# Squares of turned chunks on GpSimd and TensorE, decays in three steps, and gate and norm squares beside the inverse's levels, in the odd layer of a two-block model

## The diff under test

- The squared norms of queries and keys are no longer made by 32 ScalarE squares with accumulation behind chunk 15. For each of the 16 chunks GpSimd squares the turned silu output, and TensorE sums it over the partitions by two matmuls with a constant column of 0.25, into two spare columns of the bank that the chunk is turned back into; VectorE copies them out. One reciprocal root then serves both token tiles.
- The norms' application (`delta_unit`) and the decays' columns go beside the chunks 16 to 23.
- The decays are made in three stages with steps between them, and their two small loads are issued earlier.
- The gate's silu, before the core in two pieces of 1024 columns, comes in four pieces of 512 columns, one beside each of the first four levels of the first half's inverse. The squares of the output norm of heads 0 to 3 come beside the second half's levels, those of heads 4 to 7 ahead of the norm as before; the norm of heads 0 to 3 is applied behind the second half's values instead of its turns.
- The inverse's first level is made ahead of a step of the product and of the masks.
- The loads into the staging buffer wait for the last chunks to be turned back instead of the last silu.

```diff
--- before.py
+++ after.py
@@ -65,6 +65,7 @@
     put("fold", (i[:, None] % 32 == np.arange(2 * N_CMP)[None, :]))
     rows = np.arange(T).reshape(TT, P).T
     put("row_seen", (rows >= CMP_LEN - 1).astype(np.float32))
+    put("quarter", np.full((P, 32), 0.25))
     t, s = i[:, None] % 64, i[None, 0:64]
     put("eye64", t == s)
     for lv in range(N_LEVELS - 1):
@@ -774,7 +775,10 @@
 
         def core():
             yield from self.delta_core()
+            for tt in range(TT):
+                self.add("norm_squares", h=4, tt=tt)
             self.add("delta_norm", h=4)
+            yield 1
             yield from self.delta_out()
 
         fill(core(), self.product("od_out_a", "B", range(8), "evac_stage"))
@@ -784,6 +788,7 @@
         self.add("end")
 
     def rg_lru(self):
+        self.add("rates_load")
         self.add("rg_decay")
         yield
@@ -833,6 +838,10 @@
             t = self.at["delta_silu", n] = self.tanh()
             self.add("delta_squash", n=n, u=self.at["delta_turn", n], t=t)
 
+        def square(n):
+            if n < 16:
+                self.add("delta_square", n=n)
+
         def back(n):
             u = self.at["delta_back", n] = self.use(2 + n % 2)
             self.add("delta_back", n=n, u=u)
@@ -843,27 +852,31 @@
         while self.landed("od_d", 4096, 4112) is None:
             yield
         self.add("delta_decay", u=self.use(3))
-        for _ in range(6):
-            yield
-        self.add("delta_cols", u=self.use(3))
+        for _ in range(2):
+            yield
+        self.add("delta_rates")
+        for _ in range(2):
+            yield
+        self.add("delta_sums")
         yield
-        for n0, n1 in ((0, 16), (16, 24)):
-            yield from staggered(range(n0, n1), [turn, conv, squash, None, None, back, keep],
-                                 until=lambda n: self.landed("od_d", n * P, (n + 1) * P))
-            if n0:
-                break
+
+        def units():
+            self.add("delta_cols", u=self.use(3))
+            self.add("delta_rstd")
+            yield
             for tt in range(TT):
-                self.add("delta_squares", tt=tt)
-                yield
-                self.add("delta_rstd", tt=tt)
                 for h in (0, 8):
+                    self.add("delta_unit", tt=tt, h=h)
                     yield
-                    self.add("delta_unit", tt=tt, h=h)
-        while self.landed("od_d", 3072, 4096) is None:
-            yield
-        for tt in range(TT):
-            self.add("delta_gate", tt=tt, t=self.tanh())
-            yield
+
+        stages = [turn, conv, squash, square, None, back, keep]
+        ready = lambda n: self.landed("od_d", n * P, (n + 1) * P)
+        yield from staggered(range(16), stages, until=ready)
+        unit = units()
+        for _ in staggered(range(16, 24), stages, until=ready):
+            next(unit, None)
+            yield
+        run(unit)
 
     def delta_core(self):
         for q in range(2):
@@ -871,8 +884,6 @@
                 b = 2 * (i % 2)
                 self.add("core_turn", q=q, i=i, b=b, u=(self.use(b), self.use(b + 1)))
             self.at["core_turn", q] = tuple(self.uses)
-            if q:
-                self.add("delta_norm", h=0)
             yield 1
             for tt in range(TT):
                 u = self.at["decay", tt] = (self.use(2 * tt), self.use(2 * tt + 1))
@@ -882,6 +893,8 @@
                 u = self.at["keys", tt] = (self.use(2 * tt), self.use(2 * tt + 1))
                 self.at["core_keys", q, tt] = u[0]
                 self.add("core_keys", q=q, tt=tt, u=u, u_decay=self.at["decay", tt])
+            for tt in range(TT):
+                self.add("core_level", q=q, tt=tt)
             yield 1
             for lv in (1, 2):
                 for tt in range(TT):
@@ -905,6 +918,10 @@
                     u = (self.use(2 * tt), self.use(2 * tt + 1))
                     self.add("core_grow", q=q, lv=lv, tt=tt, u=u, grown=grown[tt])
                     grown[tt] = self.uses[2 * tt + 1]
+                if q == 0 and lv <= 4:
+                    self.add("delta_gate", tt=lv % 2, h=(lv - 1) // 2 * 4, t=self.tanh())
+                elif q and lv <= 2:
+                    self.add("norm_squares", h=0, tt=lv - 1)
                 yield
             for tt in range(TT):
                 self.add("core_bridge", q=q, tt=tt, u=self.use(2 * tt))
@@ -915,6 +932,8 @@
             self.at["core_inverse", q] = self.uses[2]
             u = (self.use(0), self.use(1))
             self.add("core_values", q=q, u=u)
+            if q:
+                self.add("delta_norm", h=0)
             yield 1
             u = self.at["core_state", q] = (self.use(0), self.use(1))
             self.add("core_state", q=q, u=u)
...
@@ -1056,6 +1075,10 @@
             return b[:, 0:P], b[:, P:3 * P]
         b = self.view(U_AT if m < 4 else U_AT2, HEADS, T)[:, h, :]
         return b[:, 0:P][:, ::-1], b[:, ::-1]
+
+    def squared(self, n):
+
+        return self.view(OD_T + (5 + n % 2) * T, T)
 
     def mlstm_rows_of(self, h):
@@ -1483,6 +1506,11 @@
         x, b = k.view(OD_T + n % 3 * T, T), 2 + n % 2
         e.wait_ge(s["silu_made"], order.at["delta_silu", n] + 1)
         free(b, u)
+        if n < 16:
+            e.wait_ge(s["delta_squares"], n + 1)
+            for tt in range(TT):
+                pe.matmul(k.bank[b][:, T + tt:T + tt + 1], k.squared(n)[:, tt * P:(tt + 1) * P],
+                          k.c("quarter", P, 0, 1), start=True, stop=True)
         turn(b, [x[:, tt * P:(tt + 1) * P] for tt in range(TT)])
 
     def core_turn(q, i, b, u):
@@ -1948,9 +1976,12 @@
             s["rg_hi_made"], 1)
 
     def delta_decay(u):
-        beta, zab, log = k.stat[:, 96:112].rearrange("p (t h) -> p t h", t=TT), k.view(OD_Z, TT, 1040), k.stat[0:8, 200:201]
+        beta, zab = k.stat[:, 96:112].rearrange("p (t h) -> p t h", t=TT), k.view(OD_Z, TT, 1040)
         projected("od_d", 4096, 4112)
         act.activation(beta, zab[:, :, 1032:1040], ACT.Tanh, scale=0.5).then_inc(s["beta_tanh"], 1)
+
+    def delta_rates():
+        log = k.stat[0:8, 200:201]
         log1p_exp(k.view(OD_F + 2 * T, T, rows=8), "rate_min", "rate_log")
         a.wait_ge(s["rates_landed"], 32)
         act.activation(log, log, ACT.Exp).then_inc(s["rates_exp"], 1)
@@ -1974,27 +2005,19 @@
     def delta_keep(n, u):
         b = 2 + n % 2
         filled(b, u)
+        if n < 16:
+            a.wait_ge(s["delta_squared"], n + 1)
         act.activation(k.view(OD_Q, TT, 3072)[:, :, n * P:(n + 1) * P], by_tokens(k.bank[b][:, 0:T]), ACT.Copy,
                        scale=0.5).then_inc(k.bank_read[b], 1)
 
-    def delta_squares(tt):
-        x, junk = k.view(OD_Q, TT, 3072), k.view(OD_T + 1536, P)
-        st = k.stat[:, 64:96].rearrange("p (t h) -> p t h", t=TT)
-        for n in (14, 15):
-            a.wait_ge(k.bank_read[2 + n % 2], order.at["delta_back", n] + 1)
-        for h in range(16):
-            a.wait_ge(s["delta_squared"], 16 * tt + h)
-            act.activation(junk, x[:, tt, h * P:(h + 1) * P], ACT.Square,
-                           accum_out=st[:, tt, h:h + 1]).then_inc(s["delta_squared"], 1)
-
-    def delta_rstd(tt):
-        st = k.stat[:, 64 + 16 * tt:80 + 16 * tt]
-        a.wait_ge(s["delta_mean"], tt + 1)
+    def delta_rstd():
+        st = k.stat[:, 64:96]
+        a.wait_ge(s["delta_mean"], 1)
         act.activation(st, st, ACT.Sqrt).then_inc(s["delta_root"], 1)
 
-    def delta_gate(tt, t):
+    def delta_gate(tt, h, t):
         projected("od_d", 3072, 4096)
-        tanh_half(k.view(OD_T, 1024), k.view(OD_Z, TT, 1040)[:, tt, 0:1024], t)
+        tanh_half(k.view(OD_F + 384, 512), k.view(OD_Z, TT, 1040)[:, tt, h * P:(h + 4) * P], t)
 
     def core_turn(q, i, b, u):
         filled(b + 1, u[1])
@@ -2033,14 +2056,17 @@
         filled(2, u[0])
         act.activation(k.core(q, 1)[1], heads4(k.bank[2][:, :]), ACT.Copy).then_inc(k.bank_read[2], 1)
 
-    def delta_norm(h):
+    def norm_squares(h, tt):
         x, junk = k.view(OD_Q, TT, 3072), k.view(OD_F + T, P)
         st = k.stat[:, 64 + 2 * h:72 + 2 * h]
         a.wait_ge(k.bank_read[0], order.at["core_last", h // 4] + 1)
-        for n in range(8):
-            tt, at = n // 4, 2048 + (h + n % 4) * P
+        for n in range(4 * tt, 4 * tt + 4):
+            at = 2048 + (h + n % 4) * P
             a.wait_ge(s["norm_squared"], 2 * h + n)
             act.activation(junk, x[:, tt, at:at + P], ACT.Square, accum_out=st[:, n:n + 1]).then_inc(s["norm_squared"], 1)
+
+    def delta_norm(h):
+        st = k.stat[:, 64 + 2 * h:72 + 2 * h]
         a.wait_ge(s["norm_mean"], h // 4 + 1)
         act.activation(st, st, ACT.Sqrt).then_inc(s["norm_root"], 1)
...
@@ -2259,10 +2285,16 @@
         wait.wait_ge(*chain.done())
 
     def softplus(out, x, tmp, sign, ready, done):
+        softplus_begin(out, x, tmp, sign, ready)
+        softplus_end(out, tmp, done)
+
+    def softplus_begin(out, x, tmp, sign, ready):
```

(72 more changed lines are left out.)

## What the kernel has to compute

```python
def odd_layer(x, norm_g, w_in, ...):
    proj = rmsnorm_2(x, norm_g) @ w_in
    xc, zc, qd, kd, vd, zd, a_pre, b_pre = split_cols(proj, OD_SIZES)
    xconv = causal_dwconv(xc, conv_c_w) + conv_c_b
    yc = rg_lru(xconv, gate_w, gate_b, lam) * jax.nn.silu(zc)
    qkv = jax.nn.silu(causal_dwconv(jnp.concatenate([qd, kd, vd], axis=-1), conv_d_w))
    q, k, v = jnp.split(qkv, 3, axis=-1)
    q = l2norm(q.reshape(b, s, H_D, HD_D))      # 8 heads of 128
    k = l2norm(k.reshape(b, s, H_D, HD_D))
    beta = jax.nn.sigmoid(b_pre)
    g = -jnp.exp(a_log) * jax.nn.softplus(a_pre + dt_bias)
    od = gated_delta_chunkwise(q, k, v, beta, g)
    yd = rmsnorm_2(od, onorm_g).reshape(b, s, W_D) * jax.nn.silu(zd)
    return jnp.concatenate([yc, yd], axis=-1) @ w_out
def l2norm(x):
    return x * lax.rsqrt(jnp.sum(x * x, axis=-1, keepdims=True) + EPS)
def gated_delta_chunkwise(q, k, v, beta, g):    # chunks of 64 tokens
    ...
    t_inv = triangular_solve(eye + a_mat, eye, lower=True, unit_diagonal=True)
    u = t_inv @ (vc * bc);  w = t_inv @ (kbeta * exp(decay))
    ...                                          # then a scan over the chunks
```

## Where the time went without the edit

| | before |
|---|---|
| time, median of 3 | 2260.34 us (2260.05 to 2261.81) |
| profiled execution, its own time | 2256.55 us |
| its span in the profile | 2254.9 us |
| TensorE matmul busy | 2172.3 us, 96% |
| VectorE busy | 1264.6 us, 56% |
| ScalarE busy | 1105.1 us, 49% |
| GpSimd busy | 149.6 us, 7% |

### Profiler output for the unedited kernel

The page is one execution under the profiler, slowest core; times in us unless marked ns, Lnnn a source line. Parts: engine busy times, 40 slices in busy tenths (PEclk is TensorE's granted clock), DMA queues, the critical chain, the costliest instruction groups (busy, mean ns, idle before and its releaser), DMA issues.

```text
span 2254.9 us, 28986 instructions
## 1 busy us (share of the span) xinstructions
PE 2172.3 (96%) x11637; PEld 1846.0 (82%) x11637; DVE 1264.6 (56%) x1835; ACT 1105.1 (49%) x1781; POOL 149.6 (7%) x150
## 2 busy tenths in 40 slices
PE   8999989999999999999999999999999999988989
PEld 6789878878888888888887888889988888877877
DVE  5454555575445555555556444655467557866555
ACT  5443445564443444444445445554455556665423
POOL 1001020001000000000000000000002000001231
PEclk9999999999999999999999999999999999999999
DMA  7645545455556566565655666655557645544225
GB/s 231 199 145 160 160 131 187 165 168 182 191 187 196 186 190 189 187 193 187 205 195 183 202 190 179 208 146 141 174 181 230 220 141 158 169 138 148 66 77 196
DMA packets 202470, 393.53 MB, mean 175 GB/s; under 512 B 12753, under 2 KB 51929, under 8 KB 200928
## 3 DMA queue, kind: packets, MB, share of 16 engines
q1 hardware_dynamic: 194896, 361.66, 52.2%
q0 software_dynamic: 7264, 29.95, 3.8%
q10 hardware_dynamic: 176, 0.07, 0.0%
HBM read 383.17 MB, written 8.45 MB: 174 GB/s over the span
## 4 chain that ended last, share of the span: by engine, by line
PE 89%; DVE 5%; ACT 4%; issue 1%; DMA 1%; POOL 0%; ACTq 0%; DVEq 0%
PE gemm L1158 26%; PE gemm L1160 26%; PE gemm L1159 26%; PE bank L1141 4%; DVE w_lo L2091 1%; ACT w_hi L1674 1%; PE bank L1236 1%; ACT arena L1987 1%; PE bank L1551 1%; PE bank L1263 0%; PE bank L1262 0%; PE bank L1541 0%; PE bank L1261 0%; PE bank L1557 0%; DMA w_raw<-in_w_in 0%
## 5 line engine op out<-in xcount | busy, mean ns | idle before, releaser
L2091 DVE TENSOR_TENSOR w_lo<-w_raw,w_hi 128x1024 fp32r<-128x1024 f32 (+5 forms) x712 | 870.9, 1228 | 726.6 <-ACT w_hi L1674 725.8
L1674 ACT ACTIVATE w_hi<-w_raw 128x1024 fp32r<-128x1024 f32 (+5 forms) x712 | 726.8, 1025 | 651.6 <-PE gemm L1160 606.2
L1158 PE MATMUL gemm<-w_hi,xA_hi 128*128 128x512 f32 (+6 forms) x1952 | 764.6, 392 | 11.6 <-DVE w_lo L2091 9.4
L1160 PE MATMUL gemm<-w_hi,xA_lo 128*128 128x512 f32 (+6 forms) x1952 | 745.4, 382 | 0.0
L1159 PE MATMUL gemm<-w_lo,xA_hi 128*128 128x512 f32 (+6 forms) x1952 | 745.2, 382 | 0.0
L1158 PEld LDWEIGHTS gemm<-w_hi,xA_hi 128*128 128x128 f32 x1952 | 372.0, 191 | 73.3 <-DVE w_lo L2091 12.7
L1160 PEld LDWEIGHTS gemm<-w_hi,xA_lo 128*128 128x128 f32 x1952 | 370.9, 190 | 61.0
L1159 PEld LDWEIGHTS gemm<-w_lo,xA_hi 128*128 128x128 f32 x1952 | 372.1, 191 | 55.9
L1158 PE MATMUL gemm<-w_hi,xB_hi 128*128 128x512 f32 x896 | 355.1, 396 | 0.0
L1160 PE MATMUL gemm<-w_hi,xB_lo 128*128 128x512 f32 x896 | 350.1, 391 | 0.0
L1159 PE MATMUL gemm<-w_lo,xB_hi 128*128 128x512 f32 x896 | 349.5, 390 | 0.0
(11 more groups left out here) (341 smaller groups left out, 1230.5 us busy)
## 6 DMA issues: line engine op xcount, KB each, us to landing
w_raw<-in_w_up SPq DMA_DIRECT2D x128, 512.0 KB, 3.7
w_raw<-in_w_down SPq DMA_DIRECT2D x128, 512.0 KB, 4.0
w_raw<-in_ev_w_in SPq DMA_DIRECT2D x112, 512.0 KB, 3.6
w_raw<-in_w_in SPq DMA_DIRECT2D x64, 512.0 KB, 3.8
w_raw<-in_od_w_in SPq DMA_DIRECT2D x64, 458.0 KB, 3.7
w_raw<-in_w_out SPq DMA_DIRECT2D x32, 512.0 KB, 3.8
w_raw<-in_ev_w_out SPq DMA_DIRECT2D x32, 512.0 KB, 4.2
w_raw<-in_od_w_in SPq DMA_DIRECT2D x32, 512.0 KB, 4.3
```

The source lines that it names most:

```text
L1158: pe.matmul(out, xh, hi, start=(k0 + j == 0), stop=False)
L1160: t = pe.matmul(out, xl, hi, start=False, stop=(k0 + j == nk - 1))
L1674: act.activation(k.w_hi[:, j % SPLIT_SLOTS, 0:GRAN * w], piece, ACT.Copy).then_inc(s["w_hi_made"], 1)
L2091: dve.tensor_tensor(k.w_lo[:, slot, cols], k.raw[:, j % RAW_SLOTS, cols], k.w_hi[:, slot, cols].bitcast(F32), ALU.subtract).then_inc(s["w_ ...
```

## On the chip

The kernel needs nearly the same time, 0.35% less.

The changed kernel takes 2252.01 us (median of 8, 2247.3 to 2253.0) against 2260.02 us for the kernel before (median of 8). The ratio is 0.9965, 95% interval 0.9954 to 0.9975: 8 us faster.

The account below looks back on a forecast made before the run. TensorE was taken to bound the kernel, its waits and the clock lost behind them to be winnable. 15 us of waits + 5 clock - 6 weight loads - 1 copies = 13 us faster: 2247 us, between 2237 and 2257.

Parts of the forecast that it names:

- The gate's term: Before the turned queries: the 4.5 us TensorE wait is the gate's tanh and silu, which leave this place; 4 us won.
- Squares and decays: Squares leave ScalarE's way: 4 of the 5.9 us wait for low halves won; 3.8 us decay wait ends: 3 us.
- The way to the other side: Turning back waits for GpSimd's squares, VectorE slowed: 6 + 6 us cost against some 4 won, 2268 us; slower: 0.08.
- The added matmuls: Sums of squares on TensorE: 32 full weight loads for one column each, at 191 ns, cost 6.1 us.
- The inverse's first level: Made right behind the keys, before the masks: 4 of 7.9 us won; in the second half GpSimd's masks end last.
- 5 us of clock: Fewer TensorE waits keep the granted clock from staying low for a while: 5 us more won, an estimate.
- 7 us of costs: Added work: 6 us of TensorE weight loads, and 1 us for VectorE's small copies and ScalarE's wait for them.

## Review

### Why the prediction was right in time and wrong in most of its terms

**The main cause.** The kernel became 8 us faster because the gate's tanh and silu left the space between the input projection and the delta rule's core: that stretch fell from 12.81 to 4.99 us, and all other stretches together stayed as long as they were. Two runs close this from both sides: with the gate alone put back the changed kernel took as long as the kernel before (ratio 0.9998), and with the gate alone moved in the kernel before it was as fast as the whole change (0.9968 against 0.9965). The rest of the change is worth 0.7 us by these ratios, give or take some 4 us (an estimate from their intervals). Both runs moved the staging loads together with the gate. That is not the cause: the loads were issued at 2064.5 us before and at 2058.3 us after, what they bring is first read some 50 us later, and no engine waited for them in either kernel. In that space the next thing on TensorE is to turn queries and keys, and VectorE and ScalarE must read those banks. Before the change they were busy with four steps of 1024 columns, one waiting for the other:

```profile
2057.74 1.04 PE L1141 MATMUL bank<-const,arena 128*128 128x128 f32 x8
...
2059.28 1.06 ACT L1855 ACTIVATE arena<-arena 128x1024 f32<-128x1024 f32 x1
2060.37 1.23 DVE L2416 SCALAR_TENSOR_TENSOR arena<-arena 128x1024 f32<-128x1024 f32 x1 [2.33 <-ACT arena L1855]
2061.63 1.06 ACT L1855 ACTIVATE arena<-arena 128x1024 f32<-128x1024 f32 x1 [1.29 <-DVE arena L2416]
...
2062.72 1.22 DVE L2416 SCALAR_TENSOR_TENSOR arena<-arena 128x1024 f32<-128x1024 f32 x1 [1.12 <-ACT arena L1855]
2063.86 0.75 DVE L2426 TENSOR_SCALAR arena<-bank 128x256 f32<-128x256 f32 x2
...
2064.34 1.97 PE L1141 MATMUL bank<-const,arena 128*128 128x128 f32 x8 [4.45 <-DVE arena L2426]
```

These are lines of the timeline of the kernel before: start, duration, engine, line, and in brackets the idle time ahead. L1141 are the turns, L1855 and L2416 the gate's tanh and silu, L2426 VectorE's reading of a turned bank. TensorE stood 4.45 us until VectorE had read the first one.

**The gate's term was too small.** The prediction gave 4 us for the gate leaving its place and counted the clock apart, as 5 us over all. The stretch fell by 7.8 us. Of these 4.8 us are waits (4.5 + 0.7 before, 0.4 after). The other 3 us go with the clock: it was 0.73 in this stretch before and 1.00 after, so TensorE ran part of the time at 1.2 instead of 2.4 GHz, behind that very wait. Eight matmul instructions of the turns took 1.97 us behind the wait and 1.04 us ahead of it. The Trainium skill, TensorE: Matmul & The Clock Gate, "What's actually happening", has the engine at 1.2 GHz after idle time and at 2.4 GHz when busy; by that rule the trace agrees, with 0.73 behind a wait of 4.45 us and 1.00 without it.

**Squares and decays: 7 us taken back on paper, none in fact.** The prediction took back 4 us of TensorE's waits for weight splits, since the squares left ScalarE, and 3 us of its wait for the decays. Both waits did shrink (5.9 to 2.6 us, 3.8 us to none), and the stage in which they lie stayed at 222.6 and 222.7 us. TensorE's waits there sum to 16.0 us before and 14.7 us after: those for evacuations grew from 1.3 to 4.9 us and those for convolved chunks from 5.0 to 7.2 us. That is the step that failed: it read each wait as time to be had, and the stage gave none of it. That TensorE, ScalarE and VectorE pass chunks round in one fixed order, and that the next link ends the wait where one link is eased, fits the rows but is argued, not shown. The clock did rise in this stage, from 0.96 to 0.99, and TensorE's busy time still grew from 206.5 to 207.9 us; with the sums of squares left out it was 204.1 us.

**The way to the other side did not come.** The prediction feared that each turning back would wait for GpSimd's square and that VectorE would be slowed beside it. In the changed kernel's stage TensorE has no wait for a square, and VectorE's busy time grew by 2.7 us, of which its 16 new copies are 2.5 us.

**The added matmuls: near in size on TensorE, but not a cost of the stage.** The prediction charged TensorE's sums of squares as 32 weight loads of 191 ns, 6.1 us. The trace has 64, since each float32 sum is two instructions:

```profile
L1512 PEld LDWEIGHTS bank<-const,arena 128*128 128x128 f32 x64 | 9.5, 193 | 0.5
```

They overlap, and the four of a chunk put off the turn behind them by 0.36 us (from 1962.81 to 1963.17 us, for one), 5.8 us for 16 chunks. With the sums left out TensorE was 3.9 us less busy and the stage was still 223.1 us long: its waits had grown by 4.2 us. In the trace they took room in which TensorE would have waited. The times of that run, 3.2 us less with a spread of nearly 4 us on either side, neither confirm a cost nor exclude one.

**The inverse's first level: gained once, lost once.** The prediction took back 4 of the 7.9 us that TensorE waited for the first level. The first half got shorter by 2.4 us (36.47 to 34.05): 4.0 us of wait went, and 2.5 us for the blocks that VectorE makes next came. With the gate moved alone in the kernel before, those waits stayed, the first half took 35.06 us, and the stretch behind it was 1.6 us longer; over both stretches that kernel gained nothing (61.8 against 61.6 us) and the changed one 2.4 us (59.3). In the second half the first level's waits went too (3.9 us), but the level matmuls then waited 10.3 us for GpSimd's masks instead of 2.1, and the half became 2.4 us longer (40.28 to 42.64). GpSimd's own order shows why:

```profile
2141.95 0.73 POOL L3023 DMA_DIRECT2D y_between<-arena  x1 [22.05 <-DVE arena L2124]
2147.70 0.72 POOL L3026 DMA_DIRECT2D arena<-x_between  x1 [5.02 <-DMA y_between<-arena]
2148.45 1.52 POOL L2991 TENSOR_TENSOR arena<-arena,const 64x256 f32<-64x256 f32 x2
```

It stores a group of the output product, waits 5.02 us until the store has landed, issues the reload of that buffer, and only then makes the masks. The prediction did say that this transfer would end last, and it still credited 4 us. The size of the loss goes with how long the store took to land: in the changed kernel with the squares back on ScalarE, and with the sums left out, GpSimd waited 3.29 and 3.13 us for it, and the second half took 40.53 and 40.02 us. With the reload, and the wait for the store ahead of it, moved behind the first masks, and nothing else changed, the second half took 36.22 us and the kernel 2245.6 us (ratio 0.9943). So the order of GpSimd's queue holds back some 5 us, 0.22% by the two ratios, from the changed kernel. How much of it the earlier first level gives was not run apart.

**The forecast time.** 2247 us, 2237 to 2257, was a range that held 2252. The sum of 13 us had 4 us of gate where 7.8 were, and 11 us of squares, decays and first level where the stages show 0; of 5 us of clock 3 came with the gate's stretch, and 7 us of costs were not felt by the stage. Misses in both directions brought it near: the direction was reasoned, the nearness of the number is in good part luck.

What stays open: why the stage with the chunks keeps its length through all variants but one. It took 222.1 to 223.1 us in all but one of the traces looked at. With the squares back on ScalarE, but beside the values' chunks, it was 227.5 us, with one wait of 12.1 us for the evacuation behind them. No run changed the order in which its links stand.

### What to carry to other kernels

Look for work that stands between two stages and isn't needed until much later: here its wait was paid in full (4.8 us), and the clock behind it too (3 us). Inside a stage where several engines pass pieces round, the waits of the bounding engine need not be a sum that can be collected (here 7 us were counted on and none came); ask of each which link ends next, and check it by the stage's length, not by the wait's own row. Before you bring work forward, read the in-order queue of the engine that makes the next operand: here a wait for a store in front of it cost some 5 us.

### What the runs showed of the hardware

- The same store of 128x2x512 float32 (512 KB) kept GpSimd waiting 2.72 us before, 5.02 us in the changed kernel, 5.19, 3.29 and 3.13 us with the gate back, the squares back and the sums left out, and 2.72 us with the gate moved alone in the kernel before. The second half's inverse followed it: 40.28, 42.64, 42.82, 40.53, 40.02 and 40.34 us. So most of the 2.4 us lost there goes with a slow landing in the profiled execution; with a quick one the second half is as long as before, though the waits for the first level went there too. The Trainium skill, DMA: Bandwidth & Descriptors, "Anatomy of one DMA — SWDGE (gpsimd) path", gives about 2.0 us fixed plus the bytes at 436 GB/s, and lays most of the fixed part on the write's receipt; the estimate by it is 3.2 us for this store. The shortest ones here come near it (2.72 + 0.72 us of issue = 3.4 us); the others took 3.9 to 5.9 us, and there the measurement decides.
- A float32 matmul with a single column is two instructions, each with a full weight load of 193 ns; back to back the four of a chunk take 0.36 us, 90 ns each.
- ScalarE stood idle 32 us in all for VectorE's 16 copies of two columns (154 ns each), since in the changed kernel ScalarE's copy of each turned-back chunk waits for VectorE's copy of its sums. The stage was as long as before (222.7 against 222.6 us), so the end did not feel it.
